# Order of load requests around the first down-projection chunk of an eight-core transformer block kernel

## What was changed

Only the order of requests in SyncE's queue changes. Blocks 4 and 5 are requested right behind block 3, in front of the first spilled pair, the second one, the store of the last hidden tile, and the residual tiles 1 to 4. Block 6 now stands in front of residual tiles 5 and 6, block 7 in front of residual tile 7. No transfer is added or dropped, and the program of every other engine stays.

```diff
             store_hidden(FT - 2)
             load_hidden(3)
             load_residual(0)
-            load(3)
+            for u in range(3, 6):
+                load(u)
             load_hidden_pair(0)
-            for u in range(3, 6):
-                if u > 3:
-                    load(u)
-                load_residual(2 * u - 5)
-                load_residual(2 * u - 4)
-                if u == 3:
-                    load_hidden_pair(1)
-                    store_hidden(FT - 1)
+            load_residual(1)
+            load_residual(2)
+            load_hidden_pair(1)
+            store_hidden(FT - 1)
+            load_residual(3)
+            load_residual(4)
+            load(6)
+            load_residual(5)
+            load_residual(6)
+            load(7)
             load_residual(KT - 1)
-            load(6)
-            load(7)
             load_hidden_pair(2)
```

## What the kernel has to compute

```python
def swiglu(h, w_gate, w_up, w_down):
    return (jax.nn.silu(h @ w_gate) * (h @ w_up)) @ w_down
...
x = x + 0.5 * swiglu(rmsnorm(x, ffn1_norm[l]), ffn1_w_gate[l], ffn1_w_up[l], ffn1_w_down[l])
```

## Where the time went without the edit

| | us |
|---|---|
| median of 3 runs | 1186.72 |
| the 3 runs | 1183.33, 1186.72, 1203.59 |
| profiled execution | 1184.47 |
| its span (slowest core; the eight lie between 1178.4 and 1182.7) | 1182.7 |
| TensorE (PE) busy | 1169.3 (99%) |
| VectorE (DVE) busy | 668.2 (56%) |
| ScalarE (ACT) busy | 409.3 (35%) |
| DMA, mean over the span | 136 GB/s |

### One profiled run, no edit

How to read it: one execution, slowest core, us unless ns; L and a number is a source line. 1 busy time by engine, 2 the same in 40 slices (tenths; PEclk the granted TensorE clock), 3 DMA queues, 4 the chain that set the end, 5 groups by cost and what they waited for, 6 DMA issues and landing times.

```text
span 1182.7 us, 15803 instructions; the slowest of 8 cores (1178.4 to 1182.7 us)
## 1 busy us (share of the span) xinstructions
PE 1169.3 (99%) x6444; PEld 1016.5 (86%) x6444; DVE 668.2 (56%) x926; ACT 409.3 (35%) x644; POOL 90.3 (8%) x83
## 2 busy tenths in 40 slices
PE   8999999999999999899999999999999999999998
PEld 7878888888888888788888888988888999999997
DVE  5897666666666666975325564264389332221063
ACT  6853433333333343443113410233065333000123
POOL 0000000000000000000002331040100431000100
PEclk9999999999999999999999999999999999999999
DMA  9523132222213267333312151244025875888872
GB/s 271 206 73 107 54 107 70 91 91 70 107 54 118 61 180 244 116 100 126 107 41 65 65 185 43 85 137 120 15 90 173 259 246 173 271 268 255 282 236 76
DMA packets 48656, 160.74 MB, mean 136 GB/s; under 512 B 5816, under 2 KB 7736, under 8 KB 48456
## 3 DMA queue, kind: packets, MB, share of 16 engines
q1 hardware_dynamic: 45648, 153.06, 40.1%
q10 hardware_dynamic: 2936, 6.67, 2.1%
HBM read 144.06 MB, written 12.06 MB: 132 GB/s over the span
## 4 chain that ended last, share of the span: by engine, by line
PE 96%; DVE 2%; issue 1%; DMA 0%; ACT 0%; POOL 0%; DVEq 0%; SPq 0%; ACTq 0%; POOLq 0%
PE ps L688 21%; PE ps L689 21%; PE ps L690 21%; PE ps L792 19%; PE ps L801 2%; PE ps L802 2%; PE ps L803 2%; PE ps L1056 1%; PE ps L1005 1%; PE ps L939 1%; PE ps L809 1%; PE ps L810 1%; PE ps L811 1%; PE ps L1103 1%; PE ps L978 1%
## 5 line engine op out<-in xcount | busy, mean ns | idle before, releaser
L688 PE MATMUL ps<-op,wa 128*128 128x512 f32 x592 | 230.8, 390 | 0.3 <-ACT kept L1252 0.3
L689 PE MATMUL ps<-op,wa 128*128 128x512 f32 x592 | 230.3, 389 | 0.0
L690 PE MATMUL ps<-op,wa 128*128 128x512 f32 x592 | 230.3, 389 | 0.0
L688 PEld LDWEIGHTS ps<-op,wa 128*128 128x128 f32 x592 | 111.1, 188 | 24.0 <-ACT kept L1252 0.7
L690 PEld LDWEIGHTS ps<-op,wa 128*128 128x128 f32 x592 | 111.1, 188 | 23.3
L689 PEld LDWEIGHTS ps<-op,wa 128*128 128x128 f32 x592 | 111.1, 188 | 23.1 <-issue 0.2
L1213 ACT ACTIVATE w_hi<-raw 128x1024 fp32r<-128x1024 f32 (+3 forms) x55 | 47.7, 875 | 131.0 <-PE ps L690 61.8
L1252 ACT ACTIVATE kept<-ps 128x512 f32<-128x512 f32 x80 | 47.8, 597 | 98.6 <-PE ps L690 98.6
L1659 DVE TENSOR_TENSOR w_lo<-raw,w_hi 128x1024 fp32r<-128x1024 f32 (+3 forms) x54 | 61.8, 1150 | 33.2 <-ACT w_hi L1213 33.1
L1723 DVE TENSOR_TENSOR wa<-waf,wa 128x2048 fp32r<-128x2048 f32 x20 | 45.8, 2292 | 48.9 <-ACT wa L1230 48.9
L1994 DVE SCALAR_TENSOR_TENSOR xt<-ps,xt 128x1024 f32<-128x1024 f32 x24 | 29.3, 1222 | 52.6 <-PE ps L690 52.6
(11 more groups left out here) (389 smaller groups left out, 2453.3 us busy)
## 6 DMA issues: line engine op xcount, KB each, us to landing
hidden_spill<-T SPq DMA_DIRECT2D x22, 512.0 KB, 8.1
raw_up<-in_w_gate SPq DMA_DIRECT2D x20, 512.0 KB, 6.3
raw_up<-in_w_up SPq DMA_DIRECT2D x20, 512.0 KB, 7.3
raw<-in_w_down SPq DMA_DIRECT2D x26, 384.0 KB, 3.5
T<-hidden_spill SPq DMA_DIRECT2D x14, 512.0 KB, 5.2
raw_more<-in_w_up SPq DMA_DIRECT2D x10, 512.0 KB, 5.0
raw_late<-in_w_gate SPq DMA_DIRECT2D x9, 512.0 KB, 4.9
raw_late<-in_w_up SPq DMA_DIRECT2D x9, 512.0 KB, 5.0
```

Of the source, the lines that this page charges most:

```text
L688: pe.matmul(dst, w[0], x_hi, start=first, stop=False, skip_group_check=True)
L689: pe.matmul(dst, w[0], x_lo, start=False, stop=False, skip_group_check=True)
L690: return pe.matmul(dst, w[1], x_hi, start=False, stop=last, skip_group_check=True)
```

## A guess before measuring

TensorE, 99% busy, was taken to bound the kernel; the profiled 1184.47 us less the 3.6 us gap gave about 1181, taken as 1182 us because the median before was higher, with a range of 1177 to 1188.

## Timing with the edit

The edit hardly moved the run time (-0.23%).

| | kernel before | with the change |
|---|---|---|
| median of 13 runs, us | 1184.72 | 1182.76 |
| ratio of the times, 95% interval | 1 | 0.9977 (0.9968 to 0.9986) |
| spans of the eight cores, profiled execution, us | 1178.4 to 1182.7 | 1176.1 to 1182.3 |
| gap of TensorE in front of the first seven-product pair, eight cores, us | 0.7 to 3.6 | none |

The median of before comes from 13 runs here, not from the three known ahead.

What follows compares the result with a forecast made beforehand.

Steps and rivals of the forecast that it cites:

- What bounds: Whole kernel: TensorE bounds at 99% busy; only its idle gap of 3.62 us before the first seven-product pair is in reach.
- The cause: From 440 to 480 us: late raw blocks delay ScalarE's high parts, VectorE waits 10.5 us, its low part comes late.
- How much VectorE had to get back: Before the pairs: of VectorE's 10.5 us of waits, getting back 3.6 us is enough to be ready in time.
- Which blocks do it: SyncE's queue: blocks 4 and 5, requested at about 428 to 429 us, wait in SBUF; 6 and 7 move up too.
- The sum: Gap before the pairs: 3.6 us less on the slowest core, nothing more; later stages move up with it.
- The other side: Spilled pairs pushed back, VectorE waits more than it gained, gap grows some 5 us, to about 1190 us; no separate chance.

## Afterwards

### Why the prediction was right, and where its size was off

**What bounds.** The prediction said that TensorE is 99% busy, and that the only idle time in reach is its gap of 3.6 us in front of the first matmul on the pairs. That held: with the change this gap is gone on all eight cores, where it had been 0.7 to 3.6 us, mean 2.0, and the kernel takes 0.9977 (0.9968 to 0.9986) of its time, 2.7 us less.

**The cause.** It said that the gap comes from raw weight blocks that arrive late: ScalarE can't make their high parts, VectorE idles for these, and is then late with the low part that opens the pairs. This is the main cause, and experiments show it from three sides. Putting blocks 4 and 5 behind all the residual tiles raised VectorE's idle time for blocks 4 to 7 from 8.9 to 16.4 us and TensorE's gaps from 2.0 to 8.1 us (means of the cores), and the kernel took 1.0068 (1.0049 to 1.0088) of its time. Core by core, the gap is VectorE's idle time less some 6.9 us, in 24 of the 26 cores that have a gap, over five kernels (before, the three partial moves, and small residual tiles); with blocks 4 and 5 late, idle time less gaps was 7.5 to 9.6 us. And when only the bytes in front of the blocks were cut, with residual tiles 1 to 7 read in a quarter and the order untouched, the gap was 0.1 us in the mean and the ratio 0.9972 (0.9960 to 0.9983), beside 0.9974 (0.9963 to 0.9985) for the change on the same chip. So nothing beyond taking the gap away shows in the gain; an effect of under about 2 us would be lost in these intervals.

**How much VectorE had to get back.** The prediction reckoned that 3.6 of the 10.5 us of waits are enough. 10.5 less 3.6 is the slack of 6.9 us that the cores of the kernel before all showed, and with the change the same core waited only 1.8 us for high parts.

**Which blocks do it.** The prediction gave the credit to blocks 4 and 5 and named 6 and 7 in passing. That was too narrow. With 4 and 5 moved alone, the wait moved on to block 6 (8.85 us on the core that had waited 7.66 for block 4), and a gap of 0.7 us in the mean stayed; with block 4 alone it moved on to block 5 (7.13 us), and 1.1 us stayed. With 6 and 7 moved alone, VectorE's idle time was 6.6 us in the mean and the gap 0.5. Only the two moves together bring the idle time far under 6.9 us, to 2.0, and take the gap away on every core.

**The sum.** "3.6 us less on the slowest core, and nothing more" was off in both halves, and the two errors cancel in part, which is luck. The 3.6 us were the gap of one core in one execution. The others had 0.7 to 3.0, and the slowest core can be one that the first 100 us of the kernel held up: in the profile with the change it was one that reached the pairs 6.2 us behind another without any gap there. On the other hand the two longest gaps cost clock as well, which the prediction left out. From the first matmul of the pairs to the first one of chunk 2 it takes 57.4 us with the change. Before, it took 57.5 us on the six cores with gaps up to 2.4 us, but 59.07 and 58.80 on the two with gaps of 2.97 and 3.62. A mean gap of 2.0 us and a mean of 0.4 by which this stretch is shorter make 2.5 us. Where the change was measured a second time, on another chip, the mean span of the cores fell by 2.35 us (1180.22 to 1177.87), and the median time of the same executions from 1185.07 to 1181.98. The prediction had 1184.47 less 3.6, about 1181, and took 1182 as the median before was higher; the median is 1182.76. Its range, 1177 to 1188, holds the time of the kernel before as well, so it is the runs above and not the number that bear the mechanism out.

**The other side.** The prediction's way to a slower kernel was that the spilled pairs come later and cost VectorE more than it gains. The sign of it is there, one wait of VectorE of 1.4 us for a spilled tile on core 2 (up to 2.2 on others), but it falls into the slack: no gap came of it.

### What to carry to other kernels

Find the first operation that a short gap of the busiest engine waits for, and add up the idle time of the engine that makes it, back to where that engine was last ahead. Here what was over a slack of 6.9 us was the gap, and once the sum was under it, more bought nothing. Transfers in one queue delay those behind them by their bytes, so put those first whose reader comes first, and move every block of the row, since the wait otherwise moves on to the next. Take the size of such a gain from all cores and several executions, not from the slowest core of one.

### What the runs showed of the hardware

A gap of about 3 us can cost TensorE more than itself. Before, on core 2 (columns: stretch in us, its length, then busy us and count of matmuls, weight loads, VectorE, ScalarE and GpSimd, granted clock, DMA share, GB/s):

```profile
470.00:480.00 10.00, 10.00 (x45) 8.02 (x43) 9.93 (x15) 4.12 (x4) 0.00 (x0) 1.00 0.14 40
480.00:484.00 4.00, 0.38 (x2) 0.33 (x2) 4.00 (x4) 0.52 (x1) 0.00 (x0) 0.89 0.00 0
484.00:486.00 2.00, 2.00 (x6) 1.52 (x6) 2.00 (x3) 0.00 (x0) 0.00 (x0) 0.50 0.27 48
486.00:488.00 2.00, 2.00 (x9) 1.64 (x8) 1.26 (x3) 0.60 (x1) 0.00 (x0) 0.87 0.95 376
488.00:490.00 2.00, 2.00 (x11) 1.64 (x10) 0.68 (x1) 0.58 (x1) 0.00 (x0) 1.00 1.02 412
```

TensorE idled until 483.70 us, and from 484 to 486 it was granted 0.50 of its clock, the lower of its levels (1.2 instead of 2.4 GHz); the matmuls followed at 0.43 us where they follow at 0.23 otherwise. The Trainium skill, TensorE: Matmul & The Clock Gate, section What's actually happening, says that "the default state is throttled, and activity releases the throttle"; the rows agree. With gaps of up to 2.4 us, the other six cores kept a granted clock of 1.00 from 480 to 500 us. The length of the gap doesn't settle it alone: with blocks 4 and 5 behind all residual tiles, core 0 fell to 0.50 after a gap of 2.74 us that ended at 462.44, and core 7 kept 1.00 after one of 3.04 us that ended at 463.33. Core 0, then core 7:

```profile
464.00:466.00 2.00, 2.00 (x6) 1.55 (x5) 2.00 (x2) 1.87 (x3) 0.00 (x0) 0.50 0.99 367
464.00:466.00 2.00, 2.00 (x11) 1.62 (x10) 2.00 (x2) 2.00 (x4) 0.00 (x0) 1.00 0.68 164
```

And a transfer of 256 KB (block 6) that core 2 asks for in a busy queue took 16.8 us from issue to landing before, and 7.8 us with the residual tiles ahead of it cut to a quarter. The two blocks for the pairs behind it, of 384 KB, took 6.4 us in the median of the profile before from 440 to 470 us. Most of such a transfer's time is here that of the queue in front of it, and not its own.
